# Pooling by differences, halved key and value products, paired attention products and early partial projections in a decoder trunk

### What does this kernel compute?

```python
D_MODEL, HEAD_DIM, WINDOW, POOL_WINDOWS = 2048, 64, 128, (2, 4, 8, 16)
for l in range(4):
    if l < 2:   # pool: mean over the last w rows of each of 4 channel groups, minus the row itself
        d = s / cnt[None, :, None] - uf[:, :, sl]
        outs.append(jnp.einsum('btc,ce->bte', d.astype(u.dtype), w_pool[g]))
        h = h + jnp.concatenate(outs, axis=-1) * scale
    else:       # q = hn @ w_q; band of 128 keys; the sink joins the denominator
        p = jnp.exp(s - m)
        p = p / (jnp.sum(p, axis=-1, keepdims=True) + jnp.exp(sk - m))
        h = h + jnp.einsum('bnkgqs,bnskd->bnqkgd', p.astype(v.dtype), v) @ w_o
    a = jax.nn.relu(_rmsnorm(h, norm_mlp[l]) @ w_up)
    h = h + (a * a) @ w_down
    if l == 1:
        hk = _rmsnorm(h, norm_kv);  k_sh = hk @ w_k;  v_sh = hk @ w_v
y = _rmsnorm(h, norm_f)
```

### Which lines change?

- Pooling with window 2: the inputs are scaled by one half, and the pooled difference is formed by one subtraction of neighbours instead of a sum and a scaled subtraction; the first 15 positions and the sample positions are treated apart, and the states that go out are scaled back.
- Keys: the 256 key channels are computed once, in 2 pieces of weights instead of 4; each half is written where it belongs, and four transfers inside SBUF fill the other halves.
- Values: for the first eight blocks only the value columns (256 of 512) are computed.
- Attention: the products with V and with ones alternate between the lower and upper 64 output partitions. The first 12 of the 16 head chunks of the first 12 projection tiles are multiplied and added during and right after the last nine steps; the projection stage then has only 4 chunks left for these tiles.
- MLP ends: in the last eight double steps the four weight sums of the next pair come together. GpSimd's sums of squares stand between the last weight transfers and wait for these weight sums.
- The order of the weights' places in the ring changes with it.

```diff
...
-        PAIRS = ((0, 2, 4), (0, 2, 4), (0, 2, 4), (4, 0, 2))
+        PAIRS = ((0, 2, 4), (0, 2, 4), (4, 0, 2), (2, 4, 0))
...
-        KV = [("wk", f) for f in range(4)] + [("wv", f) for f in range(4)]
+        KV = [("wk", f) for f in range(2)] + [("wv", f) for f in range(4)]
         AT = [[("wq", j, f) for f in range(16)] + [("wo", j, d) for d in range(16)] for j in range(2)]
         for i, key in enumerate(KV + AT[0]):
             put(key, i % 6)
         for i, key in enumerate(AT[1]):
-            put(key, i % 6)
+            put(key, (i + 4) % 6)
...
+            if c in (2, 5, 9):
+
+                g_.wait_ge(*dve[ph].by(("T4", {2: 61, 5: 62, 9: 63}[c])))
...
-                             func=AF.Copy).then_inc(A.mark(("past", c)))
+                             func=AF.Copy, scale=0.5 if c < 4 else 1.0).then_inc(A.mark(("past", c)))
...
+                back = 2.0 if c < 4 else 1.0
+                a.activation(out=pp[:, c, :], in_=x[:, e1 - 15:e1], func=AF.Copy, scale=back)
+                a.activation(out=pst[:, c], in_=sview(x, l, 8, 23), func=AF.Copy, scale=back).then_inc(A.mark(("po", c)))
...
+            v.tensor_scalar(out=half, in0=gv[:, l, 0:4], scalar1=0.5, scalar2=None, op0=ALU.mult).then_inc(V.mark("half"))
+            v.wait_ge(*V.by("half"))
...
-                ga = gv[:, l, c:c + 1]
+                ga = half[:, c:c + 1] if g == 0 else gv[:, l, c:c + 1]
...
-                if wnd == 2:
-                    v.tensor_tensor(out=s[:, 16:n], in0=x[:, 16:n], in1=x[:, 15:n - 1], op=ALU.add).then_inc(V.mark(("S", c)))
-                else:
-                    v.tensor_tensor_scan(out=s[:, 16:n], data0=x[:, 16:n], data1=x[:, 16 - wnd:n - wnd], initial=0.0,
-                                         op0=ALU.add, op1=ALU.subtract).then_inc(V.mark(("S", c)))
+                if g == 0:
+                    v.tensor_tensor(out=t15[:, 0:15], in0=x[:, f0:f0 + 15], in1=x[:, f0 - 1:f0 + 14],
+                                    op=ALU.add).then_inc(V.mark(("S", c)))
+                    v.tensor_tensor(out=dc[:, 0:PE_ - co], in0=x[:, 31:15 + PE_ - cx], in1=x[:, 32:16 + PE_ - cx],
+                                    op=ALU.subtract).then_inc(V.mark(("dp", c)))
+                    v.wait_ge(*V.by(("S", c)))
+                    v.scalar_tensor_tensor(out=t15[:, 0:15], in0=t15[:, 0:15], scalar=2.0, in1=invc[:, g, 0:15],
+                                           op0=ALU.mult, op1=ALU.mult).then_inc(V.mark(("t15", c)))
+                    v.tensor_tensor(out=dc[:, PE_ - co:W - co].rearrange("p (s t) -> p s t", t=8), in0=sview(x, l, 14, 22),
+                                    in1=sview(x, l, 15, 23), op=ALU.subtract)
+                    v.wait_ge(*V.by(("t15", c)))
+                    v.scalar_tensor_tensor(out=dc[:, HALO - co:HALO - co + 15], in0=x[:, f0:f0 + 15], scalar=-2.0,
+                                           in1=t15[:, 0:15], op0=ALU.mult, op1=ALU.add).then_inc(V.mark(("d", c)))
+                    continue
+                v.tensor_tensor_scan(out=s[:, 16:n], data0=x[:, 16:n], data1=x[:, 16 - wnd:n - wnd], initial=0.0,
+                                     op0=ALU.add, op1=ALU.subtract).then_inc(V.mark(("S", c)))
...
+                    together = x // NX == NGR - 1
+                    if x % 2 == 0 and not together:
                         dve_sum(v, l, k, 3)
                     down(x, 6, 1, 0)
-                    if x % 2 == 0:
+                    if x % 2 == 0 and not together:
                         dve_sum(v, l, k, 4)
                     down(x, 2, 0, 0, 1)
                     down(x, 3, 1, 0, 6)
-                    if x % 2 == 1 and x < LAST:
+                    if x % 2 == 1 and x < LAST and not together:
                         dve_sum(v, l, k + 1, 1)
                     down(x, 7, 1, 1, 5)
                     if x % 2 == 1 and x < LAST:
-                        dve_sum(v, l, k + 1, 2)
+                        for i in (1, 2, 3, 4) if together else (2,):
+                            dve_sum(v, l, k + 1, i)
...
-            for f in range(4):
+            for f in range(2):
...
+                a = 256 if i < 8 else 0
                 for k in range(NCH):
-                    mm = t_.matmul(psb[2 + i % 3][0:r, :], lhsT=hk[:, k, c0 - 32:c0 - 32 + r],
-                                   rhs=wslot(("wv", k // 4))[:, (k % 4) * 512:(k % 4 + 1) * 512], start=(k == 0),
+                    mm = t_.matmul(psb[2 + i % 3][0:r, a:512], lhsT=hk[:, k, c0 - 32:c0 - 32 + r],
+                                   rhs=wslot(("wv", k // 4))[:, (k % 4) * 512 + a:(k % 4 + 1) * 512], start=(k == 0),
...
+            for c in range(8, NCH):
+                left(c)
...
-                    left(2 * i)
-                    left(2 * i + 1)
+                    left(i)
...
-                    v.tensor_tensor(out=kT[:, f, c0 - 32:c0 - 32 + w], in0=psb[KB[n % 4]][:, 0:w], in1=rstd[:, c0:c0 + w],
-                                    op=ALU.mult).then_inc(V.mark(("k", n)))
+
+                    v.tensor_tensor(out=kT[0:64, 2 * f, c0 - 32:c0 - 32 + w], in0=psb[KB[n % 4]][0:64, 0:w],
+                                    in1=rstd[0:64, c0:c0 + w], op=ALU.mult)
+                    v.tensor_tensor(out=kT[64:128, 2 * f + 1, c0 - 32:c0 - 32 + w], in0=psb[KB[n % 4]][64:128, 0:w],
+                                    in1=rstd[64:128, c0:c0 + w], op=ALU.mult).then_inc(V.mark(("k", n)))
...
+            s.wait_ge(*V.by(("k", 5)))
+            for f in range(2):
+                s.dma_start(out=kT[64:128, 2 * f, :], in_=kT[0:64, 2 * f, :]).then_inc(ld_kd.mark(("low", f)), 16)
+                s.dma_start(out=kT[0:64, 2 * f + 1, :], in_=kT[64:128, 2 * f + 1, :]).then_inc(ld_kd.mark(("high", f)), 16)
...
+        NPT = 12
+        def pe_part(t_, j, n):
             ph = f"a{j}"
             V, P = dve[ph], pe[ph]
             d, (c0, w) = n // 3, TB[n % 3]
             key = ("wo", j, d)
-            if n >= 2:
-                t_.wait_ge(*V.by(("p", n - 2)))
+            t_.wait_ge(*V.by(("pp", n - 2) if n >= 2 else ("q", 46 + n)))
+            t_.wait_ge(*V.by(("o", 26)))
+            t_.wait_ge(*loaded(key))
+            for f in range(12):
+                mm = t_.matmul(psb[6 + n % 2][:, 0:w], lhsT=wslot(key)[:, f * 128:(f + 1) * 128],
+                               rhs=qb_[f // 4][:, f % 4, c0 - HALO:c0 - HALO + w], start=(f == 0), stop=(f == 11))
+            mm.then_inc(P.mark(("pp", n)))
+        def dve_part(v, j, n):
+            ph = f"a{j}"
+            V, P = dve[ph], pe[ph]
+            d, (c0, w) = n // 3, TB[n % 3]
+            v.wait_ge(*P.by(("pp", n)))
+            v.tensor_tensor(out=h[:, d, c0:c0 + w], in0=psb[6 + n % 2][:, 0:w], in1=h[:, d, c0:c0 + w],
+                            op=ALU.add).then_inc(V.mark(("pp", n)))
+        def pe_project(t_, j, n):
+            ph = f"a{j}"
+            V, P = dve[ph], pe[ph]
+            d, (c0, w) = n // 3, TB[n % 3]
+            key = ("wo", j, d)
+            t_.wait_ge(*V.by(("p", n - 2) if n >= 2 else ("pp", NPT - 2 + n)))
             t_.wait_ge(*V.by(("o", NST - 1)))
             t_.wait_ge(*loaded(key))
-            for f in range(NCH):
+            f0 = 12 if n < NPT else 0
+            for f in range(f0, NCH):
                 mm = t_.matmul(psb[6 + n % 2][:, 0:w], lhsT=wslot(key)[:, f * 128:(f + 1) * 128],
-                               rhs=qb_[f // 4][:, f % 4, c0 - HALO:c0 - HALO + w], start=(f == 0), stop=(f == NCH - 1))
+                               rhs=qb_[f // 4][:, f % 4, c0 - HALO:c0 - HALO + w], start=(f == f0), stop=(f == NCH - 1))
...
+                t_.wait_ge(*ld_kd.by(("high", 1)))
...
-                for p in range(2):
-                    lo = p * 64
-                    if qb < 8:
-                        for kb in range(2):
-                            wt = v_sb[qb + kb][:, g * 64:(g + 1) * 64] if which == 0 else ones64
-                            mm = t_.matmul(out[lo:lo + 64, :], lhsT=wt, rhs=e[:, kb * 2 + p, :], start=(kb == 0),
+                if qb < 8:
+                    for kb in range(2):
+                        wt = v_sb[qb + kb][:, g * 64:(g + 1) * 64] if which == 0 else ones64
+                        for lo in (0, 64):
+                            mm = t_.matmul(out[lo:lo + 64, :], lhsT=wt, rhs=e[:, kb * 2 + lo // 64, :], start=(kb == 0),
                                            stop=(kb == 1 and which == 0))
-                        if which == 1:
+                    if which == 1:
+                        for lo in (0, 64):
                             mm = t_.matmul(out[lo:lo + 64, :].rearrange("a (j n) -> a j n", j=4), lhsT=ones64[0:64, :],
-                                           rhs=skr[0:64, j, p, 4 * g:4 * g + 4].unsqueeze(2).broadcast_to([64, 4, 128]),
+                                           rhs=skr[0:64, j, lo // 64, 4 * g:4 * g + 4].unsqueeze(2).broadcast_to([64, 4, 128]),
                                            start=False, stop=True)
...
```

(75 more changed lines are left out.)

2 lines of the change are left out of this document (removed).

### What did one profiled run look like?

How to read it: one execution, slowest core, us unless ns; L and a number is a source line. 1 busy time by engine, 2 the same in 40 slices (tenths; PEclk the granted TensorE clock), 3 DMA queues, 4 the chain that set the end, 5 groups by cost and what they waited for, 6 DMA issues and landing times.

```text
span 4745.7 us, 96461 instructions; the slowest of 8 cores (4704.9 to 4745.7 us)
## 1 busy us (share of the span) xinstructions
PE 4440.5 (94%) x34203; PEld 3308.5 (70%) x34206; DVE 3430.7 (72%) x5985; ACT 1241.1 (26%) x2471; POOL 445.3 (9%) x656
## 2 busy tenths in 40 slices
PE   3799999995799999999998999999989899999996
PEld 1577777773577777775444788888854368888885
DVE  6888888888888888883242588888853348888887
ACT  3422111122422211124243311222244332211222
POOL 0000000003000000003000000000030000000002
PEclk7899999997899999998897999999999799999998
DMA  4244444441243443433322344444442134444444
GB/s 112 54 72 72 78 74 72 75 82 32 40 78 72 76 77 72 80 73 58 61 36 37 63 85 86 81 84 88 81 72 41 27 56 88 81 82 87 84 81 118
DMA packets 91853, 340.40 MB, mean 72 GB/s; under 512 B 10688, under 2 KB 12160, under 8 KB 90880
## 3 DMA queue, kind: packets, MB, share of 16 engines
q0 software_dynamic: 86400, 311.89, 36.9%
q1 hardware_dynamic: 4992, 22.34, 1.4%
HBM read 635.84 MB, written 11.19 MB: 136 GB/s over the span
## 4 chain that ended last, share of the span: by engine, by line
PE 88%; DVE 7%; issue 2%; ACT 2%; DMA 1%; DVEq 0%; POOL 0%; ACTq 0%; SPq 0%; POOLq 0%
PE ps L536 36%; PE ps L521 35%; PE ps L899 5%; PE ps L922 5%; PE ps L983 3%; DVE t_arena L390 1%; PE ps L986 1%; PE ps L817 1%; DVE t_arena L395 1%; PE ps L799 1%; DVE t_arena L380 1%; DMA t_h<-x 1%; PE ps L951 1%; DVE t_h L369 1%; PE ps L433 0%
## 5 line engine op out<-in xcount | busy, mean ns | idle before, releaser
L536 PE MATMUL ps<-t_arena,t_ring 128*128 128x264 bf16 (+2 forms) x14336 | 1750.3, 283 | 33.4 <-DVE t_h L710 19.9
L521 PE MATMUL ps<-t_arena,t_ring 128*128 128x264 bf16 (+2 forms) x14336 | 1729.6, 283 | 4.1 <-DVE t_arena L302 3.6
L536 PEld LDWEIGHTS ps<-t_arena,t_ring 128*128 128x128 bf16 x14336 | 1386.2, 98 | 387.7 <-issue 72.2
L521 PEld LDWEIGHTS ps<-t_arena,t_ring 128*128 128x128 bf16 x14336 | 1401.6, 98 | 322.5 <-issue 6.2
L710 DVE TENSOR_TENSOR t_h<-ps,t_h 128x528 f32<-128x528 f32 (+2 forms) x1792 | 1289.0, 739 | 171.4 <-PE ps L536 157.3
L573 ACT ACTIVATE t_arena<-ps 128x264 f32<-128x264 f32 (+2 forms) x768 | 311.2, 405 | 1663.4 <-PE ps L521 1654.7
L578 ACT ACTIVATE t_arena<-ps 128x264 bf16<-128x264 f32 (+2 forms) x768 | 309.7, 405 | 854.9 <-DVE ps L656 852.1
L656 DVE SCALAR_TENSOR_TENSOR ps<-ps,t_rstd 128x264 f32<-128x264 f32 (+2 forms) x768 | 349.6, 459 | 249.7 <-PE ps L521 194.4
L1221 POOL DMA_DIRECT2D t_ring<-wu x256 | 135.7, 530 | 1874.7 <-DVE ps L656 776.7
L1221 POOL DMA_DIRECT2D t_ring<-wd x256 | 135.6, 531 | 1597.5 <-PE ps L536 757.7
L899 PE MATMUL ps<-t_arena,t_ring 128*128 128x352 bf16 x1536 | 261.5, 333 | 1.5 <-ACT t_rstd L240 1.5
(11 more groups left out here) (105 smaller groups left out, 2477.2 us busy)
## 6 DMA issues: line engine op xcount, KB each, us to landing
t_ring<-wu POOLq DMA_DIRECT2D x256, 512.0 KB, 5.7
t_ring<-wd POOLq DMA_DIRECT2D x256, 512.0 KB, 6.4
t_ring<-wq POOLq DMA_DIRECT2D x32, 512.0 KB, 5.7
t_ring<-wo POOLq DMA_DIRECT2D x32, 512.0 KB, 5.1
t_h<-x SPq DMA_DIRECT2D x4, 2432.0 KB, 23.0
y<-t_arena SPq DMA_DIRECT2D x16, 528.0 KB, 4.3
t_ring<-wp POOLq DMA_DIRECT2D x8, 512.0 KB, 7.6
t_ring<-wkd POOLq DMA_DIRECT2D x4, 512.0 KB, 6.2
```

The costliest lines, as they stand in the source:

```text
L521: mm = t_.matmul(psb[b][:, 0:n], lhsT=wt[:, kk * 128:(kk + 1) * 128], rhs=hn7[l][:, kk, LEFT[i], s, :], start=(i in (1, 5, 2) and kk == 0) ...
L536: mm = t_.matmul(psb[b + s][:, 0:n], lhsT=wt[:, o + u * 128:o + (u + 1) * 128], rhs=a7[l][:, u, LEFT[i], s, :], start=(i in (1, 5, 2) and ...
```

### How fast was the old version?

| | |
|---|---|
| median of 2 timed runs | 4965.83 us (4963.86 to 4967.79) |
| the profiled execution: its own time | 4747.26 us |
| the profiled execution: its span | 4745.7 us, slowest of 8 cores (4704.9 to 4745.7) |
| mean granted TensorE clock of that core | 0.952 of full speed |
| PE busy | 4440.5 us (94%) |
| DVE busy | 3430.7 us (72%) |
| ACT busy | 1241.1 us (26%) |
| POOL busy | 445.3 us (9%) |
| chain that ended last | PE 88%, DVE 7%, issue 2%, ACT 2%, DMA 1% |
| of it, MLP lines L536 and L521 | 36% and 35% |
| PE waited for DVE in the MLP (L536, for L710 and L630) | 19.9 and 4.7 us |
| PE waited for POOL at the norm (L266) | 6.2 us |

### Did it help?

The edit saved 3.2% of the run time.

The changed kernel takes 0.9681 of the time of the kernel before (95% interval 0.9623 to 0.9738): 3.2% faster, where 4.0% was forecast. The medians over all runs are 4918.54 us (4564.79 to 5311.02, 12 runs) and 5000.18 us (before, 4722.33 to 5435.77, 10 runs); both contain executions in which the cores of one die or of both ran at a lower granted clock, and the ratio leaves those out. The profiled execution took 4589.65 us where the one before took 4747.26.

A forecast was written before the change was run, and what follows sets the result against it. TensorE was taken to set the end, with 88% of the chain. Attention 142, keys and values 35, pooling 10 and MLP ends 5 summed to 192 us of 4746, 4.0%; on 4965.8 about 4770 us, range 4720 to 4830.

The forecast's parts named there:

- the largest term: Attention, both layers: paired product order and early partial projections take off 71 us a layer, 142 us in all.
- That products of the two column halves overlap when they alternate: Attention's value and denominator products: pairing all twelve takes 1.35 us, 0.85 less in each of 27 steps, 23 us a layer.
- That the early partial projections are absorbed by waits: Attention's last nine steps: twelve partial projections keep TensorE busy at a higher clock and leave the projection stage, 21 us.
- The steps without queries: Attention's last nine steps, 70 us at clock 0.63: a step takes 3.8 to 4.3 us, 34 us less.
- The steps with queries: Attention's 27 steps with queries: the paired product order saves 0.85 us in each, 23 us a layer.
- Keys and values: Key and value stages: half the key matmuls go, 19 of 40 us, and value columns, 16 of 42; 35 us.
- Pooling: Pooling, where vector work is critical: four chunks a layer save 1.3 us each, 10 us in all.
- MLP ends: Ends of the MLPs: the batch of four sums delays a product but no longer collides with GpSimd; 5 us less.
- The absolute time: Whole kernel: 192 us of 4746, 4.0%, taken on 4965.8 for about 4770 us, range 4720 to 4830.
- The rival: MLPs: fewer idle stretches lower the granted clock by 6%, giving back 200 us, for 4975 us; within 2% had 0.06.

### Why was the prediction right in direction, too high in its gain and off in its absolute time?

**The main cause of the outcome is the attention.** Put into the kernel before by itself (the paired product order and the early partial projections), it took 0.9738 of the time, 114 us of the median core's 4711.5; the whole change took 0.9681, 141 us of the median core. The prediction named this as the largest term, and for the right reasons; its size was wrong. With the old product order put back into the changed kernel, the attention took 58 us more; without the early partial projections it took 45 us more than with both. Between the slowest cores of the two profiles 158 us went, of 192 forecast: attention gave 115 instead of 142, the MLPs took 6 more instead of 5 less, and keys, values and pooling gave 3 more than forecast. Three steps failed: the gain of the attention steps without queries, which did most to make the forecast gain too large; the small term of the MLPs' ends, wrong in sign; and the base off which the gain was taken, which put the absolute time outside the range.

- **That products of the two column halves overlap when they alternate: right.** The forecast put the products of a step, which it counted as twelve, at 1.35 us instead of 2.2, 0.85 less. There are ten; they take 1.31 us, and with the old order put back they took 2.16 us and a step 4.64 instead of 3.80 us, some 58 us in both layers. Of the 0.85 us, 0.33 come from the two products of 64 rows that add the attention sinks to the denominator and now follow the others as a pair; the forecast did not tell them apart, so that its size was hit so closely is in part luck. The trace of before showed it in one place: the first four products lasted 0.63 us, under the 0.85 that their columns take in a row. The Trainium skill, "TensorEngine Tiling (Array Packing)", section "Key Properties", states that different tiles can run loads and matmuls in parallel and that a change of the tiling mode drains the engine; the trace agrees with the first. On the second it shows only that a 64-row product by itself takes 0.33 us until the next matmul, and that the pair, which now comes once per step, takes 0.33 us as well; what a change of the mode costs by itself no run here shows.

- **That the early partial projections are absorbed by waits: right.** These are the first 12 of 16 head chunks of twelve projection tiles, put into and behind the last nine steps. The projection stage lost 20.7 and 20.2 us a layer (21 forecast). Without them the stretch from the last query to the projection was as long (45.5 and 46.7 us, against 44.7 with them): TensorE then waited 1.98 us a step, at clock 0.65, the products of four times 512 columns lasting 1.07 us instead of 0.62.

- **The steps without queries: the step that failed.** The prediction took 34 us off a 70 us stretch and gave 7 back for three late parts, 27 us net a layer. Measured by medians: 16 and 17 us. The step after the change was right, 3.80 us of 3.8 to 4.3 (without the parts it was 4.90). The stretch before was read too long: 70 us was a window cut by eye, for nine steps 7.8 us each, while the step of that trace repeats every 6.41 us and the time from the last query to the first projection was 60.8 and 61.8 us (medians). The first 10 us of the window still held queries. So the steps gave 20 and 21 us instead of 34, and the late parts cost 3.8 us instead of 7 (from the last step's products to the projection 5.49 instead of 1.69 us). Together that is some 21 us too much over both layers.

- **The steps with queries: right per step, a little high in sum.** 0.87 us a step where 0.85 was forecast (5.22 and 7.61 us became 4.35 and 6.73). The stretch gave 18.8 and 24.1 us on the slowest cores, where the forecast had 23 for each, since the slowest core after the change took 5.18 and 8.07 us for its first thirteen steps in layer 2, at a granted clock of 0.82. Half of the cores of that execution began the first attention at a lower clock.

- **Keys and values: right for the core that it was read from.** Half of the key products and almost half of the value columns were to go, 35 us; it was 36.5 us between the slowest cores. Both of these ran the stage at clock 0.81 to 0.84. A core that ran it at 0.97 to 0.98 both times went from 68.8 to 39.1 us, 29.7 us less; the median gained 26.4 us.

- **Pooling: right.** 10 us forecast by shorter VectorE work, 12 measured. A chunk lost a sum of 1.49 us where the forecast counted 1.3, and TensorE's wait for the first pooled chunks fell from 23.4 to 17.4 us in layer 0 and from 23.2 to 17.3 us in layer 1.

- **MLP ends: wrong in sign.** In the last group of each MLP the four weight sums of VectorE come in one go, and GpSimd's sums of squares wait for them. 5 us less were forecast, since the batch would no longer collide with GpSimd. The last groups of the four MLPs grew from 466.7 to 474.2 us. The collision is real, and to hold GpSimd's sums back is worth 9.5 us (457.3 us with the weight sums spread again). That kernel took 0.9637 of the time (0.9619 to 0.9654), an interval that overlaps the changed kernel's, so the cost of the batch is shown by the stages and not by the whole time. The batch costs 17 us: the forecast named its delay and did not price it. TensorE's second product needs the first sum, and the outputs behind the batch free the banks of the next products; they came 5.2 us late in layer 1.

- **The absolute time: the base was the step that put it outside the range.** The sum, 4.0%, was worked out on the profiled execution of 4746 us and then taken off 4965.8 us, the median of two other executions, for 4770. That base does not hold still: with the later executions the kernel before spread from 4722.33 to 5435.77 us, median 5000.18. The changed kernel took 4564.79 to 4590.49 us in five of twelve executions and 4889.39 to 5311.02 in the other seven; none lies within 4720 to 4830, and the median, 4918.54 us, is the middle of two of the longer ones. The gain alone would not have left the range: 3.2% off 4965.8 us is 4807. On the profiled execution of 4747.26 us the forecast 192 us would have given 4555, and 4589.65 was measured, the same miss of some 34 us as in the stages. What the change does is in the ratio, 0.9681 against the forecast 0.960.

- **The rival did not come.** It was that the granted clock falls by 6% through the MLPs. The clock did not fall with fewer idle stretches; it rose, from 0.952 to 0.965 on the slowest core, and the MLPs' middle groups of 113 and 102 us did not change.

### What carries over to other kernels?

Measure a stretch between two instructions that bound it, and count its period; a window cut by eye can hold a neighbour's work, and here it made 34 us a layer of a gain of 21. Take a forecast of the absolute time off the same execution that the stages were read from. Where products use half of the array's columns, let neighbours in the queue differ in their half; where an engine waits on a chain of others, work that it will have to do later is free there and keeps the clock up. A batch of short sums on a shared queue delays everything behind it: price it at the first consumer, even when the sums themselves get faster.

### What did the runs show of the hardware?

VectorE's sum of two bf16 SBUF operands (1024 columns) takes 0.68 us alone and 2.74 to 2.90 us beside GpSimd's f32 sums, which follow each other every 2.8 us: one VectorE sum gets through for each of GpSimd's. In the same stretches VectorE's sums with one operand in PSUM keep their 0.77 us. The Trainium skill, "SBUF — State Buffer", section "SBUF: two separate sides", states that an operation of VectorE with two SBUF inputs and one of GpSimd that reads SBUF exclude each other for a whole instruction; the trace agrees.

The chain of one attention step shows the clock's part: with the same products, a step without early projections takes 4.90 us with 1.98 us of idle TensorE in it (clock 0.65 over the window), and one with them 3.80 us with 1.96 us more work in it (0.95).

The first groups of the MLPs of layers 2 and 3 took 105.1 us in the changed kernel's medians and 103.4 to 103.8 us in most of the other kernels (105.1 again in layer 3 with the attention changed alone, and with only GpSimd's place undone). The MLP weights' transfers landed in 7.6 us where they took 5.7 and 6.4 before, but in 7.5 and 7.7 also with only the batch undone, where the first groups took 103.4 and 103.5. No run was made on this, and its cause stays open.
